# Gate/up products of 64 experts as three single-pass products of rounded parts and remainders

## What was changed

Gate and up of an expert now land in one buffer each, as whole rows of 8 KB for each partition. ScalarE rounds them to float32r (high) and VectorE subtracts to get the remainder (low), in two halves; the remainder overwrites the landed weights. ScalarE rounds the whole block of transposed rows, and VectorE makes its remainder. TensorE takes three float32r products in place of one float32 product. The weights have three buffers instead of four, with two more for the rounded parts. ScalarE alone copies the down product's result. The loop runs over six experts with three ahead of it and one behind. The loads, the splits, the waits and TensorE's order within an expert, cut to what matters:

```diff
-def experts_in_order(eng, expert, n):
-
-    for u in range(4):
+def experts_in_order(eng, expert):
+
+
+    for u in range(3):
         expert(u, u, 0)
-    with eng.Fori(1, n // 4) as i:
-        for j in range(4):
-            expert(4 * i + j, j, i)
+    with eng.Fori(0, (NEXP - 4) // 6) as i:
+        for s in range(3, 9):
+            expert(6 * i + s, s, i)
+    expert(NEXP - 1, NEXP - 1, 0)
+
+
+def among(s, i, m):
+
+
+    return s // m + (6 // m) * i
+
+
+def turns(b, m):
+
+
+    return len(range(b, NEXP, m))
...
-        gu = [sb(f"gu{j}", [P, NK, 2 * DE], F32, at) for j, at in
-              enumerate((at_r4, at_raw, at_split[1], at_split[0]))]
-        dn = [sb(f"dn{j}", [P, 2, D], F32, at) for j, at in
-              enumerate((0, 8 * KB, at_r5, at_r5 + 8 * KB))]
+        at_gu = (at_r4, at_raw, at_split[1])
+        gu = [sb(f"gu{b}", [P, 2, NK, DE], F32, at) for b, at in enumerate(at_gu)]
+        gu_l = [sb(f"gu_l{b}", [P, 2, NK, DE], F32R, at) for b, at in enumerate(at_gu)]
+        gu_h = [sb(f"gu_h{m}", [P, 2, NK, DE], F32R, at) for m, at in enumerate((at_split[0], at_r5))]
         xg = [sb(f"xg{n}", [P, D], F32, (16 + 4 * n) * KB) for n in range(2)]
-        xgT = [sb(f"xgT{n}", [P, NK, P], F32, (24 + 4 * n) * KB) for n in range(2)]
+        xgT_h = sb("xgT_h", [P, NK, P], F32R, 24 * KB)
+        xgT_l = sb("xgT_l", [P, NK, P], F32R, 28 * KB)
...
+        dn = [sb(f"dn{b}", [P, 2, D], F32, at) for b, at in enumerate((0, 8 * KB, spot2[0]))]
+        spot2[0] += 8 * KB
...
-            def gu_load(e, j):
+            def gu_load(e, b):
                 for n, w in enumerate(("w_gate_e", "w_up_e")):
-                    sp.dma_start(gu[j][:, :, n * DE:(n + 1) * DE],
-                                 A[w][bass.ds(e, 1)].rearrange("o (p k) f -> p (o k) f", k=NK)).then_inc(gu_landed[j], 16)
-
-            def dn_load(e, j):
-                sp.dma_start(dn[j][:, :, :], A["w_down_e"][bass.ds(e, 1)].rearrange("o (p k) f -> p (o k) f", k=2)
-                             ).then_inc(dn_landed[j], 16)
+                    sp.dma_start(gu[b][:, n, :, :].rearrange("p k f -> p (k f)"),
+                                 A[w][bass.ds(e, 1)].rearrange("o (p k) f -> p (o k f)", k=NK)).then_inc(gu_landed[b], 16)
+
+            def dn_load(e, b):
+                sp.dma_start(dn[b][:, :, :].rearrange("p k f -> p (k f)"),
+                             A["w_down_e"][bass.ds(e, 1)].rearrange("o (p k) f -> p (o k f)", k=2)
+                             ).then_inc(dn_landed[b], 16)
...
+                def next_load(e, s):
+                    wait_in_loop(gu_done, ps_no * NEXP + e - 2)
+                    gu_load(e, s % 3)
+                    wait_in_loop(dn_done, ps_no * NEXP + e - 2)
+                    dn_load(e, s % 3)
+
+                next_load(3, 3)
+                with sp.Fori(0, (NEXP - 4) // 6) as i:
+                    for s in range(4, 10):
+                        next_load(6 * i + s, s)
...
-            def xgt_copy(n, count):
+            def xgt_hi(count):
                 act.wait_ge(xgt_done, count)
-                nc.scalar.activation(xgT[n][:, 0:HK, :], ps[:, 0, :].rearrange("p (k s) -> p k s", k=HK),
-                                     ACT.Copy).then_inc(xgt_act, 1)
-
-            def experts_of_pass(ps_no):
+                nc.scalar.activation(xgT_h[:, :, :], ps[:, 0:2, :].rearrange("p b (k s) -> p (b k) s", k=HK),
+                                     ACT.Copy).then_inc(xgt_high, 1)
+
+            def experts_of_pass(ps_no, first=False):
                 T0, E0, S0 = ps_no * (NEXP + 1), ps_no * NEXP, ps_no * (16 * NEXP // 2)
-                def rows_out(v, n, scattered_before):
+                def high(e, s, i):
+
+                    act.wait_ge(gu_landed[s % 3], ps_no * (32 * turns(s % 3, 3)) + 32 * (among(s, i, 3) + 1))
+                    if s >= 2:
+                        act.wait_ge(gu_done, E0 + e - 1)
+                    for n in range(2):
+                        at = slice(n * HK, (n + 1) * HK)
+                        nc.scalar.activation(gu_h[s % 2][:, :, at, :], gu[s % 3][:, :, at, :], ACT.Copy).then_inc(gu_high, 1)
+
+                def rows_out(v, s, i):
                     act.wait_ge(dn_done, E0 + v + 1)
-                    wait_any(act, scattered[n], S0 + scattered_before)
-                    nc.scalar.activation(y_sb[n][:, 0:W], aux[:, 2, :], ACT.Copy).then_inc(y_act, 1)
-
-                def expert(u, j, r):
+                    wait_any(act, scattered[s % 2], S0 + 16 * among(s, i, 2))
+                    nc.scalar.activation(y_sb[s % 2][:, :], aux[:, 2:4, :].rearrange("p c n -> p (c n)"),
+                                         ACT.Copy).then_inc(y_ready_x, 1)
+
+                def expert(u, s, i):
+                    if s == 0 and first:
+                        act.wait_ge(wp_added, NT)
+                    if s < NEXP - 1:
+                        high(u + 1, s + 1, i)
                     act.wait_ge(gu_done, E0 + u + 1)
                     nc.scalar.activation(sg[:, :], ps[:, 2, 0:DE], ACT.Silu).then_inc(silu_ready, 1)
-                    xgt_copy((j + 1) % 2, T0 + u + 2)
-                    if j or not isinstance(u, int):
-                        rows_out(u - 1, (j - 1) % 2, 32 * r + 16 * ((j - 1) // 2))
+                    xgt_hi(T0 + u + 2)
+                    if s:
+                        rows_out(u - 1, s - 1, i)
                     act.wait_ge(hidt_done, E0 + u + 1)
                     nc.scalar.activation(hidT[:, :, :], aux[:, 0, 0:2 * P].rearrange("p (k s) -> p k s", k=2),
                                          ACT.Copy).then_inc(hidt_ready, 1)
-                xgt_copy(0, T0 + 1)
-                experts_in_order(act, expert, NEXP)
-                rows_out(NEXP - 1, 1, 16 * (NEXP // 2 - 1))
-
-            experts_of_pass(0)
+                if first:
+                    act.wait_ge(slice_done, S + 16)
+                high(0, 0, 0)
+                xgt_hi(T0 + 1)
+                experts_in_order(act, expert)
...
-            def xgt_copy(n, count):
-                dve.wait_ge(xgt_done, count)
-                nc.vector.tensor_copy(xgT[n][:, HK:NK, :], ps[:, 1, :].rearrange("p (k s) -> p k s", k=HK)).then_inc(xgt_dve, 1)
+            def xgt_lo(count):
+                dve.wait_ge(xgt_high, count)
+                TT(xgT_l[:, :, :], ps[:, 0:2, :].rearrange("p b (k s) -> p (b k) s", k=HK), xgT_h[:, :, :].bitcast(F32),
+                   ALU.subtract).then_inc(xgt_low, 1)
...
+                def low(e, s):
+
+                    for n in range(2):
+                        dve.wait_ge(gu_high, 2 * (E0 + e) + n + 1)
+                        at = slice(n * HK, (n + 1) * HK)
+                        TT(gu_l[s % 3][:, :, at, :], gu[s % 3][:, :, at, :], gu_h[s % 2][:, :, at, :].bitcast(F32),
+                           ALU.subtract).then_inc(gu_low, 1)
+
...
-                def rows_out(v, n, scattered_before):
-
-                    dve.wait_ge(dn_done, E0 + v + 1)
-                    wait_any(dve, scattered[n], S0 + scattered_before)
-                    nc.vector.tensor_copy(y_sb[n][:, W:2 * W], aux[:, 3, :]).then_inc(y_dve, 1)
-
-                def expert(u, j, r):
-                    onehot_of(j % 2, u + 2, L0 + u + 1)
+                def expert(u, s, i):
+                    onehot_of(s % 2, u + 2, L0 + u + 1)
+                    if s < NEXP - 1:
+                        low(u + 1, s + 1)
                     dve.wait_ge(gu_done, E0 + u + 1)
                     dve.wait_ge(silu_ready, E0 + u + 1)
                     dve.wait_ge(list_ready, L0 + u + 1)
-                    STT(hid[:, :], ps[:, 2, DE:2 * DE], cw[j][:, :], sg[:, :], ALU.mult, ALU.mult).then_inc(hid_ready, 1)
-                    list_of((j + 2) % 4, L0 + u + 3)
-                    xgt_copy((j + 1) % 2, T0 + u + 2)
-                    if j or not isinstance(u, int):
-                        rows_out(u - 1, (j - 1) % 2, 32 * r + 16 * ((j - 1) // 2))
-
-                    wait_any(dve, scattered[j % 2], S0 + 32 * r + 16 * (j // 2))
-                    rows_of((j + 2) % 4, L0 + u + 3)
-
-                experts_in_order(dve, expert, NEXP)
-                rows_out(NEXP - 1, 1, 16 * (NEXP // 2 - 1))
+                    STT(hid[:, :], ps[:, 2, DE:2 * DE], cw[s % 6][:, :], sg[:, :], ALU.mult, ALU.mult).then_inc(hid_ready, 1)
+                    xgt_lo(T0 + u + 2)
+                    list_of((s + 2) % 6, L0 + u + 3)
+
+                    wait_any(dve, scattered[s % 2], S0 + 16 * among(s, i, 2))
+                    rows_of((s + 2) % 6, L0 + u + 3)
+
+                experts_in_order(dve, expert)
...
-                def down(v, j, r):
+                def down(v, s, i):
                     pe.wait_ge(hidt_ready, E0 + v + 1)
-                    pe.wait_ge(dn_landed[j], 16 * (W0 + r + 1))
-                    wait_any(pe, y_act, E0 + v)
-                    wait_any(pe, y_dve, E0 + v)
```

(112 more changed lines are left out.)

## What the kernel has to compute

```python
combine = jnp.zeros((T, N_EXPERTS), jnp.float32).at[jnp.arange(T)[:, None], eidx].set(wsel)
hg = jnp.einsum('td,edf->tef', xb, w_gate_e)        # w_gate_e: 64 x 1024 x 256
hu = jnp.einsum('td,edf->tef', xb, w_up_e)
hid = jax.nn.silu(hg) * hu * combine[..., None].astype(xb.dtype)
routed = jnp.einsum('tef,efd->td', hid, w_down_e)   # w_down_e: 64 x 256 x 1024
```

## Baseline

| | before |
|---|---|
| time, median of 3 runs | 1481.02 us (1479.06 to 1485.05) |
| the profiled execution: its own span | 1483.3 us |
| TensorE matmuls busy | 1392.3 us (94%) |
| VectorE / ScalarE busy | 548.5 us (37%) / 345.2 us (23%) |
| chain that ended last | TensorE 87%, VectorE 8% |
| of it gate/up products / down products | 29% / 15% of the span |
| 1000 to 1100 us: TensorE busy, granted clock | 100.00 us, 1.00 of full speed |
| 1000 to 1100 us: DMA engines busy, rate | 92%, 314 GB/s |
| 1300 to 1380 us: TensorE busy, granted clock | 70.78 us, 0.94 |
| gate / up / down load, issue to landing, median | 9.9 / 12.1 / 6.8 us |

### One profiled run, no edit

One profiled execution on the slowest core, in us unless ns is written; L12 is line 12 of the kernel. 1 busy time (PEld: TensorE's weight loads), 2 busy tenths in 40 slices (PEclk: granted clock), 3 DMA queues, 4 the chain that ended last, 5 costly groups with the idle time before them and its releaser, 6 DMA issues.

```text
span 1483.3 us, 15842 instructions
## 1 busy us (share of the span) xinstructions
PE 1392.3 (94%) x5357; PEld 897.1 (60%) x5357; DVE 548.5 (37%) x1219; ACT 345.2 (23%) x526; POOL 249.8 (17%) x224
## 2 busy tenths in 40 slices
PE   6999999999999899899999999999999999997951
PEld 5887787877887788645444455444454444543740
DVE  4333445243344465622222222222222222222498
ACT  4312423422343223111111111111111111112211
POOL 2000003000000014211111111111111111111376
PEclk9999999999999999999999999999999999999976
DMA  6231210312324244699998999999998999982851
GB/s 228 85 114 57 83 60 28 114 57 85 114 100 164 85 142 148 217 349 341 329 315 306 314 309 323 307 316 315 322 314 294 303 325 319 333 275 81 354 226 57
DMA packets 197094, 319.15 MB, mean 215 GB/s; under 512 B 16232, under 2 KB 150976, under 8 KB 188480
## 3 DMA queue, kind: packets, MB, share of 16 engines
q1 hardware_dynamic: 172416, 273.69, 53.9%
q0 software_dynamic: 18784, 33.63, 6.2%
q10 hardware_dynamic: 5856, 11.34, 2.2%
HBM read 314.40 MB, written 38.80 MB: 238 GB/s over the span
## 4 chain that ended last, share of the span: by engine, by line
PE 87%; DVE 8%; issue 2%; ACTq 1%; ACT 1%; DMA 0%; POOL 0%; POOLq 0%; DVEq 0%
PE ps L1859 29%; PE aux L1850 15%; PE ps L1556 11%; PE ps L1558 11%; PE ps L1557 11%; PE ps L1822 4%; DVE yt L1487 2%; PE ps L1742 1%; PE aux L1871 1%; DVE state L1123 1%; PE aux L1636 1%; PE aux L1703 0%; PE aux L1638 0%; PE aux L1637 0%; DMA xg<-x_rows,ixg 0%
## 5 line engine op out<-in xcount | busy, mean ns | idle before, releaser
L1859 PE MATMUL ps<-gu,xgT 128*128 128x512 f32 x1024 | 451.9, 594 | 1.6 <-ACT xgT L955 1.6
L1859 PEld LDWEIGHTS ps<-gu,xgT 128*128 128x128 f32 x1024 | 190.7, 191 | 217.3 <-issue 215.3
L1850 PE MATMUL aux<-dn,hidT 128*128 128x512 f32 x512 | 230.4, 593 | 0.8 <-ACT hidT L974 0.8
L1446 DVE SCALAR_TENSOR_TENSOR hid<-ps,cw,sg 128x256 f32<-128x256 f32 x64 | 31.0, 484 | 396.6 <-PE ps L1859 396.6
L1021 DVE TENSOR_TENSOR w_l<-raw,w_h 128x2048 fp32r<-128x2048 f32 x41 | 94.0, 2291 | 196.3 <-ACT w_h L727 196.2
L1850 PEld LDWEIGHTS aux<-dn,hidT 128*128 128x128 f32 x512 | 92.5, 191 | 92.8 <-issue 91.8
L659 POOL DMA_INDIRECT xg<-x_rows,ixg x66 | 67.3, 1020 | 469.9 <-issue 350.1
L727 ACT ACTIVATE w_h<-raw 128x2048 fp32r<-128x2048 f32 x48 | 91.8, 1915 | 193.4 <-PE ps L1558 176.5
L969 ACT ACTIVATE sg<-ps 128x256 f32<-128x256 f32 x64 | 24.5, 383 | 398.7 <-PE ps L1859 398.7
L1556 PE MATMUL ps<-xT_h,w_h 128*128 128x512 f32 x256 | 101.9, 398 | 0.0
L1558 PE MATMUL ps<-xT_h,w_l 128*128 128x512 f32 x256 | 101.1, 395 | 0.0
(11 more groups left out here) (310 smaller groups left out, 1782.7 us busy)
## 6 DMA issues: line engine op xcount, KB each, us to landing
gu<-in_w_gate_e SPq DMA_DIRECT2D x64, 1024.0 KB, 9.9
gu<-in_w_up_e SPq DMA_DIRECT2D x64, 1024.0 KB, 12.1
dn<-in_w_down_e SPq DMA_DIRECT2D x64, 1024.0 KB, 6.8
raw<-in_w_in SPq DMA_DIRECT2D x28, 1024.0 KB, 4.9
yt<-y_rows SPq DMA_DIRECT2D x3, 4096.0 KB, 15.3
raw<-in_w_pa SPq DMA_DIRECT2D x4, 1024.0 KB, 5.0
raw<-in_w_pb SPq DMA_DIRECT2D x4, 1024.0 KB, 4.9
raw<-in_w_out SPq DMA_DIRECT2D x4, 1024.0 KB, 5.0
```

The source lines that it names most:

```text
L1850: ins = mm(aux[:, 2 + c, :], hidT[:, k, :], dn[j][:, k, c * W:(c + 1) * W], start=(k == 0), stop=(k == 1))
L1859: ins = mm(ps[:, 2, :], xgT[j % 2][:, k, :], gu[j][:, k, :], start=(k == 0), stop=(k == NK - 1))
```

## On the chip

Run time went up by 9.7%.

| | before | after |
|---|---|---|
| time, median | 1480.04 us (1476.53 to 1485.05, 4 runs) | 1626.75 us (1613.78 to 1631.02, 4 runs) |
| ratio after to before, 95% interval | | 1.0967 [1.0933, 1.1002] |
| span of the profiled execution | 1483.3 us | 1612.0 us |
| first to last write of expert rows | 640.3 to 1365.0 us | 645.3 to 1496.5 us |
| per expert (by 63 distances) | 11.50 us | 13.51 us |

The account below looks back on a forecast made before the run. TensorE was taken to bound the expert stage, 11.61 us per expert falling to 10.15. The sum 1481 - 93 + 30 (stalls) + 8 (start) = 1426 us became 1420 us, as stalls may overlap, between 1393 and 1455.

Parts of the forecast that it names:

- The gain: TensorE's gate/up product: 5.4 us instead of about 6.9, about 1.45 us less per expert, some 93 us over 64 experts.
- The splits: Per expert, ScalarE gets 3.8 us of rounding and VectorE 4.6 us of remainders; neither engine is full within 10.15 us.
- two-expert loop of ScalarE, VectorE and TensorE: Copies, rounding, remainders, products and transposes in one loop: about 20 us for two experts, just below TensorE's 20.3.
- 0.5 us of stalls per expert: Loads and gathered rows, 3 MB and more in 10.15 us with one buffer less: stalls of 30 us in all.
- The gather: Next list about 5 us behind the product in VectorE's order, gather needs 5.1 us: again just fits.
- The longer rows: Loads have 10.15 us instead of 11.61 and one buffer less, though in longer rows; no size given.
- The start cost: At the start, the first split waits for buffers the routing stage still uses: about 8 us.
- The way to the other side: Weights or gathered rows land late each time, rounding holds the hidden values: 12 us per expert, about 1514 us.
- The chance of 0.07: Whole kernel: the chance given to the change making it slower, against 0.90 for faster by over 0.5%.
- two loops: Two-expert loop of about 20 us against TensorE's 20.3; list about 5 us behind the product plus gather of 5.1 us.

## Review

### Why the prediction was wrong

The forecast was 1420 us, 4% faster; the change made the kernel 9.7% slower (1627 against 1480 us). The main cause is that the gather of each expert's rows (an indirect DMA that GpSimd issues when VectorE has made the list of rows) comes late in about every second expert. With every gather still issued, but none waited for, the changed kernel took 1450 us instead of 1627.

**The gain: right.** Eight groups of three single-pass products were to take 5.4 us instead of 6.9. In the trace after, one group takes 0.68 us, which makes 5.44 us for eight.

**The splits: right in size, not the pace.** Rounding 3.8 us and remainders 4.6 us per expert were read from the projections (1915 and 2291 ns), and came out as 1913 and 2288 ns. The two-expert loop of ScalarE, VectorE and TensorE was forecast just below TensorE's own 20.3 us. With no gather waited for, an expert took 10.88 us instead of 10.15; the excess comes with a wait of 2 us per expert of ScalarE's rounding for the up load, and with late hidden values; what each is worth was not measured. The 0.5 us of stalls per expert that the forecast allowed for is near this 0.7 us, and leaves nothing for the gather.

**The gather: the step that failed.** The prediction put the next list about 5 us behind the product, took 5.1 us for the gather from the trace before, and found that this "again just fits", an expert having 10.15 us. Where the rows had come in time, the next gather did go out 5.05 us behind the product (1020.87 to 1025.92 us of the trace), but it landed 9.8 us later: 14.9 us, not 10.1, and TensorE stood idle for 4.4 us. Where the rows had come late, the next gather went out 10.5 us behind the product (1003.44 to 1013.98). Three things were overlooked:

1. It is a loop through VectorE. In the kernel before, VectorE made the next list ahead of the copy of the gathered rows; the change put the list behind the remainder of these rows. So each of the 44 gathers between 700 and 1300 us goes out 4.9 to 5.7 us after the transposes of the rows before it began, however late those were. With the list put ahead of that remainder, and nothing else changed, the kernel took 1492 us instead of 1627, and an expert 11.65 us instead of 13.51. That swap also brought the gathers out ahead of the loads, so its 134 us belong to this point and the next together.
2. The 5.1 us belonged to another moment. In the kernel before, the gather went out 2.3 us ahead of the next expert's loads. In the changed kernel, between 700 and 1300 us, 25 of 44 gathers went out within 0.6 us of the down load and landed in 8.5 to 10.1 us; the 19 that went out 1.4 to 1.9 us ahead of it landed in 3.6 to 4.8 us. TensorE had to wait for 29 of 51 between 700 and 1400 us. The longer rows, which the prediction counted as a help, made this worse: with gate and up loaded in pieces of 1 KB the gathers beside the loads landed in 5.8 to 8.9 us, and the kernel took 1528 us. The same long rows in the kernel before cost nothing that can be told (1486 against 1483 us), since its gathers had time to spare. The trace agrees in direction, 8.5 to 10.1 us against 5.8 to 8.9, with the weight queue's packets down from 172416 to 57728 for the same 273.69 MB; the turns themselves no trace here shows.
3. Idle time has a second price. TensorE's granted clock, as the mean of each 100 us, fell from 1.00 to between 0.86 and 0.91, and after a wait the transposes took 1.97 us instead of 1.14 and the down product 5.27 instead of 3.60. Against the run without the gather's wait, 1.70 us more per expert were idle and 0.94 us more were busy. The Trainium skill, page "TensorE: Matmul & The Clock Gate", section "Part 1: The HAM clock gate (the "warmup" mystery)", names 1.2 and 2.4 GHz as the two states. The trace agrees: after 4.59 us of idle time the weight loads of the down product stand 0.86 us apart, where TensorE had not waited 0.43 us, the factor of two between these levels.

The sum with the measured terms: 11.50 us before, less 1.44 for the products (6.88 - 5.44), plus 0.82 for late loads and splits (10.88 - 10.06, a remainder and not a measurement of its own), plus 2.63 for the gather (13.51 - 10.88), gives 13.5 us. It must close, as the last two terms are differences; what it tells is their sizes. The start cost was of the right size: the first expert's rows go out 5 us later in the changed kernel and 10 us later in the run without the wait, against 8 forecast.

**The way to the other side** was half right. "Gathered rows land late" named the cause, but the prediction let it act through the rounding and the hidden values, each time, with 12 us per expert and 1514 us. It acted on the transposes, in 29 of 51 experts, with 13.5 us per expert. The chance of 0.07 was too small: two loops were each found to fit with nothing to spare.

What is not settled: how the 0.7 us that remain without the gather divide between the three buffers, the late up load, the order of ScalarE's work and VectorE's waits for the scatter (142.1 us in 55 waits between 700 and 1300 us). Nor is it settled how the 134 us of the swap divide between the loop and the gather's place ahead of the loads. No run took these apart. With both edits together, list first and 1 KB pieces, the kernel took 1480 us, no better than before, with the DMA engines 92 to 93% busy. Neither repair tried here, nor both together, reaches the 1420 us.

### What to carry to other kernels

When work is added to an engine that also prepares an indirect DMA, follow the loop from the DMA's landing through that engine to the next issue, and compare the sum with the new period. A landing time is good only for its place among the other transfers: find in the timeline what will be issued beside it after the change. Put the short work that starts a transfer ahead of long work that only a later product needs.

### What the runs showed of the hardware

A gather of up to 128 rows of 4 KB landed in 3.6 to 4.8 us when it was issued 1.4 to 1.9 us ahead of three loads of 1 MB each, and in 8.5 to 10.1 us when it was issued within 0.6 us of the first of them; this is one kernel, with gate and up in rows of 8 KB. With these two in pieces of 1 KB the gathers beside the loads landed in 5.8 to 8.9 us. The long rows do need less of the DMA engines: in the kernel before, 314 GB/s took a share of 0.92 with 1 KB pieces and 318 GB/s a share of 0.85 with 8 KB rows. So the gathers beside the loads were slower on engines that had more room: between 1000 and 1200 us they were busy for 0.69 to 0.73 of the time in the changed kernel, and for 0.86 to 0.90 with the 1 KB pieces.

The three products of rounded parts and remainders (float32r) started 0.23 us apart, with 512 columns each, so 0.68 us for a step; the float32 product needed two passes 0.43 us apart for the same step, 0.86 us. TensorE's granted clock showed its lower level after waits of 4.4 and 4.6 us: there the weight loads of the down product stood 0.86 us apart instead of 0.43.
